# Expert rows weighted on their way out of PSUM and added into a token table in DRAM by the scatter

### Which function is being tuned?

```python
def moe_ffn(h, w_router, b_router, w_gate_up, b_gate_up, w_down, b_down):
    logits = jnp.dot(hf, w_router) + b_router
    top_logit, top_e = lax.top_k(logits, TOP_K)          # 4 of 32 experts per token
    weights = jax.nn.softmax(top_logit, axis=-1)
    ...
    def expert_block(args):
        xb, e = args
        gu = xb @ w_gate_up[e] + b_gate_up[e]
        gate = jnp.minimum(gu[:, :D_FF], SWIGLU_LIMIT)
        up = jnp.clip(gu[:, D_FF:], -SWIGLU_LIMIT, SWIGLU_LIMIT)
        act = (up + 1.0) * gate * jax.nn.sigmoid(SWIGLU_ALPHA * gate)
        return act @ w_down[e] + b_down[e]
    ys = lax.map(expert_block, (xs, block_e)).reshape(n_rows, D)
    return jnp.zeros((n_tok, D), h.dtype).at[row_tok].add(ys * row_w[:, None])

# reference(): one layer, 512 tokens of 1024 float32
h = rms_norm(x, g_norm_mix) * (1.0 + sc1) + sh1
x = x + gt1 * token_mixer(h, ...)
h = rms_norm(x, g_norm_ffn) * (1.0 + sc2) + sh2
x = x + gt2 * moe_ffn(h, ...)
return rms_norm(x, g_final)
```

### Which lines change?

ScalarE multiplies each row by its routing weight as it copies a tile from PSUM to `Y`. The scatter adds the rows into `acc`, a table in DRAM with one row per token and 128 spare rows for empty slots; no slot is skipped any more. GpSimd zeroes the table ahead of the routed part. The weights of the slots come out of the same matmul that makes the slot tables, split in a high and a low part, so the routing has three tables instead of two. In the loop, the landing of the scatter is awaited after the next tile's gather has been issued. The tail reads 512 rows instead of 2,048 and has no weighting left. Left out below are the addresses, the semaphores' names and the constants.

```diff
@@ -99,7 +99,7 @@
           w_gate_up, b_gate_up, w_down, b_down, g_final, onehot, masks, out):
     band_dram = nc.dram_tensor("band_dram", (12, P, BAND), F32, kind="Internal").ap()
     h2_dram = nc.dram_tensor("h2_dram", (T, D), F32, kind="Internal").ap()
-    ys = nc.dram_tensor("ys", (T * TOPK, D), F32, kind="Internal").ap()
+    acc = nc.dram_tensor("acc", (T + P, D), F32, kind="Internal").ap()
     ctx = ExitStack()
     with ctx:
...
@@ -397,6 +402,7 @@
             for t in range(NT):
                 if t == NT - 1:
                     sp.wait_ge(wout_done, NT)
+                    sp.wait_ge(y_added, 16)
                     for k in range(RING):
                         load_gu(0, k, k)
                 sp.wait_ge(xn_ready, NT + t + 1)
@@ -423,10 +429,9 @@
                 load_dn(e, (GU + q) % RING, q)
             sp.wait_ge(pe_chunk, last_tile * CHUNKS + CHUNKS)
             sp.dma_start(GF[:], rep(g_final, D)).then_inc(misc_in, 16)
-            sp.wait_ge(y_stored, last_tile * 16 + 16)
+            sp.wait_ge(y_added, last_tile * 16 + 32)
             for t in range(NT):
-                sp.dma_start(GR[:, t], ys[t * P * TOPK:(t + 1) * P * TOPK, :].rearrange("(p j) d -> p j d", j=TOPK)
-                             ).then_inc(rows_in[t], 16)
+                sp.dma_start(AC2[:, t, :], acc[t * P:(t + 1) * P, :]).then_inc(rows_in[t], 16)
             for t in range(NT):
                 sp.wait_ge(final_ready, t + 1)
                 sp.dma_start(out_v[:, t, :], AC2[:, t, :]).then_inc(stored, 16)
@@ -651,7 +656,7 @@
             pe.wait_ge(slots_placed, 1)
             for n in range(NT * TOPK):
-                mm = pe.matmul(PS[:, 6, 0:96], SLOTS[:, n, :], WHO[:, n].rearrange("p a i -> p (a i)"),
+                mm = pe.matmul(PS[:, 6, 0:144], SLOTS[:, n, :], WHO[:, n].rearrange("p a i -> p (a i)"),
                                start=(n == 0), stop=(n == NT * TOPK - 1))
             mm.then_inc(slots_ready, 1)
...
@@ -896,7 +900,8 @@
             def keep_y(i):
                 act.wait_ge(pe_chunk, i * CHUNKS + (GU + CHUNKS))
                 act.wait_ge(y_free, i + 1)
-                act.activation(Y[:], PSF[:, 6 * 512:8 * 512], ACT.Copy).then_inc(y_kept, 1)
+                act.wait_ge(weight_ready, i + 1)
+                act.activation(Y[:], PSF[:, 6 * 512:8 * 512], ACT.Copy, scale=WC[:, 0:1]).then_inc(y_kept, 1)
             for s in range(3):
                 hi(0, s - GU)
@@ -921,16 +926,10 @@
             keep_turned(i + 1)
             act.wait_ge(pe_chunk, i * CHUNKS + CHUNKS)
             act.wait_ge(y_free, i + 1)
-            act.activation(Y[:], PSF[:, 6 * 512:8 * 512], ACT.Copy).then_inc(y_kept, 1)
-
-            def weigh(t):
-                act.wait_ge(rows_in[t], 16)
-                act.activation(AC2[:, t, :], GR[:, t, 0, :], ACT.Copy, scale=WJ[:, t, 0:1]).then_inc(first_ready, 1)
-
-            weigh(0)
+            act.wait_ge(weight_ready, i + 1)
+            act.activation(Y[:], PSF[:, 6 * 512:8 * 512], ACT.Copy, scale=WC[:, 0:1]).then_inc(y_kept, 1)
+
             for t in range(NT):
-                if t + 1 < NT:
-                    weigh(t + 1)
                 act.wait_ge(sum_ready, t + 1)
                 act.activation(FJ[:, t, :], AC2[:, t, :], ACT.Square,
                                accum_out=ss[:, t:t + 1]).then_inc(squares, 1)
@@ -1200,7 +1199,12 @@
                 last = v.tensor_scalar(SLOTS[:, n, :], IOTA[:], MA[:, n:n + 1], None, ALU.is_equal)
             step(last)
             v.tensor_tensor(WHO[:, :, 0, :], INT[:], TOKV[:].unsqueeze(2).broadcast_to([P, NC, 48]), ALU.mult)
-            v.tensor_tensor(WHO[:, :, 1, :], INT[:], ROWV[:].unsqueeze(2).broadcast_to([P, NC, 48]), ALU.mult
+            for t in range(NT):
+                last = v.tensor_tensor(WTS[:, t * TOPK:(t + 1) * TOPK, :], INT[:, t * TOPK:(t + 1) * TOPK, :],
+                                       WJ[:, t, 0:TOPK].unsqueeze(2).broadcast_to([P, TOPK, 48]), ALU.mult)
+            step(last)
+            step(v.tensor_copy(WHO[:, :, 1, :], WTS[:]))
+            v.tensor_tensor(WHO[:, :, 2, :], WTS[:], WHO[:, :, 1, :].bitcast(F32), ALU.subtract
                             ).then_inc(slots_placed, 1)
             step(v.tensor_tensor(TT, IOTA48.unsqueeze(2).broadcast_to([1, 48, E]), tend[0:1].unsqueeze(1).broadcast_to([1, 48, E]), ALU.is_ge))
@@ -1209,9 +1213,13 @@
             v.tensor_scalar(LAST[0:1, 0:1], tend[0:1, E - 1:E], -1.0, None, ALU.add).then_inc(routed, 1)
             v.wait_ge(slots_ready, 1)
-            step(v.tensor_scalar(EMPTY[:], PS[:, 6, 48:96], 0.0, float(2 * T * TOPK), ALU.is_equal, ALU.mult))
-            v.tensor_tensor(TOKF[:, 0, :], PS[:, 6, 0:48], EMPTY[:], ALU.add)
-            v.scalar_tensor_tensor(out=TOKF[:, 1, :], in0=PS[:, 6, 48:96], scalar=-1.0, in1=EMPTY[:],
+            v.tensor_scalar(EMPTY[:], PS[:, 6, 0:48], 0.0, float(2 * T), ALU.is_equal, ALU.mult)
+            v.tensor_scalar(EROW[:], PS[:, 6, 0:48], 0.0, SPARE[:, 0:1], ALU.is_equal, ALU.mult)
+            step(v.tensor_copy(SLOTW[:], PS[:, 6, 48:96]))
+            v.tensor_tensor(SLOTW[:], SLOTW[:], PS[:, 6, 96:144], ALU.add)
+            v.scalar_tensor_tensor(out=TOKF[:, 0, :], in0=PS[:, 6, 0:48], scalar=-1.0, in1=EMPTY[:],
+                                   op0=ALU.add, op1=ALU.add)
+            v.scalar_tensor_tensor(out=TOKF[:, 1, :], in0=PS[:, 6, 0:48], scalar=-1.0, in1=EROW[:],
                                    op0=ALU.add, op1=ALU.add).then_inc(tables_ready, 1)
@@ -1277,10 +1285,6 @@
             for t in range(NT):
                 v.wait_ge(rows_in[t], 16)
-                v.wait_ge(first_ready, t + 1)
-                for j in range(1, TOPK):
-                    step(v.scalar_tensor_tensor(out=AC2[:, t, :], in0=GR[:, t, j, :], scalar=WJ[:, t, j:j + 1],
-                                                in1=AC2[:, t, :], op0=ALU.mult, op1=ALU.add))
                 v.tensor_tensor(AC2[:, t, :], AC2[:, t, :], ROW["gt2"][:], ALU.mult).then_inc(gated_sum, 1)
                 if t >= 1:
                     finish(t - 1)
@@ -1335,6 +1339,10 @@
                 second(u)
             g.wait_ge(set_free, len(UNITS))
+            g.wait_ge(mod_used, 4 + 16)
+            step(g.memset(ZERO[:], 0.0))
+            g.dma_start(acc.rearrange("(t p) d -> p t d", p=P), ZERO[:].unsqueeze(1).broadcast_to([P, NT + 1, D])
+                        ).then_inc(y_added, 16)
             g.iota(IOTAE, pattern=[[1, E]], base=0, channel_multiplier=0, allow_small_or_imprecise_dtypes=True)
             g.iota(IOTA48, pattern=[[1, 48]], base=0, channel_multiplier=0, allow_small_or_imprecise_dtypes=True)
             step(g.iota(IOTA[:], pattern=[[1, P]], base=0, channel_multiplier=0, allow_small_or_imprecise_dtypes=True))
...
@@ -1365,11 +1373,12 @@
             def scatter(i):
                 g.wait_ge(y_kept, i + 2)
+                g.tensor_copy(WC[:, 0:1], SLOTW[:, bass.ds(i + 1, 1)]).then_inc(weight_ready, 1)
                 g.tensor_copy(ROWC[:, 0:1], TOKF[:, 1, bass.ds(i, 1)]).then_inc(row_step, 1)
                 g.wait_ge(h2_out, 16 * NT)
                 g.wait_ge(row_step, i + 2)
-                g.indirect_dma_start(ys, bass.IndirectOffsetOnAxis(ap=ROWC[:, 0:1], axis=0), Y[:], None,
-                                     bounds_check=T * TOPK - 1, oob_is_err=False).then_inc(y_stored, 16)
+                g.indirect_dma_start(acc, bass.IndirectOffsetOnAxis(ap=ROWC[:, 0:1], axis=0), Y[:], None,
+                                     compute_op=ALU.add).then_inc(y_added, 16)
             def selector(e):
                 g.tensor_copy(SEL[:], ID2[:, bass.ds(e, 1)].broadcast_to([P, P])).then_inc(sel_ready, 1)
@@ -1389,6 +1398,7 @@
             step(g.memset(XG[:], 0.0))
             g.wait_ge(tables_ready, 1)
             g.sem_inc(row_step, 1)
+            g.tensor_copy(WC[:, 0:1], SLOTW[:, 0:1]).then_inc(weight_ready, 1)
             step(g.tensor_copy(TOKC[:, 0:1], TOKF[:, 0, 0:1]))
             g.wait_ge(h2_out, 16 * NT)
             gather(0, None)
@@ -1401,11 +1411,13 @@
                 e = g.value_load(TILE_E[0:1, bass.ds(i + 1, 1)], min_val=0, max_val=E - 1)
                 g.wait_ge(sel_used, i + 1)
                 selector(e)
+                g.wait_ge(y_added, i * 16 + 16)
+                g.sem_inc(y_free, 1)
                 gated(i + 2)
                 scatter(i)
-                g.wait_ge(y_stored, i * 16 + 16)
-                g.sem_inc(y_free, 1)
             i = last_tile
+            g.wait_ge(y_added, i * 16 + 16)
+            g.sem_inc(y_free, 1)
             scatter(i)
             g.wait_ge(gathered, last_tile * 16 + 32)
```

More of the change, by code:

```diff
@@ L156, in build @@
         TOKF = at("TOKF", 190, [P, 2, 48])
+        SLOTW = at("SLOTW", 190.625, [P, 48])
+        SPARE = at("SPARE", 190.8125, [P, 1])
+        WC = at("WC", 190.84375, [P, 1])
         TOKC = at("TOKC", 190.5, [P, 2], I32)
@@ L160, in build @@
         TOKV = at("TOKV", 192.5, [P, NT * TOPK])
```

(17 more changed lines are left out.)

### Where does the old version spend its time?

How to read it: one execution, slowest core, us unless ns; L and a number is a source line. 1 busy time by engine, 2 the same in 40 slices (tenths; PEclk the granted TensorE clock), 3 DMA queues, 4 the chain that set the end, 5 groups by cost and what they waited for, 6 DMA issues and landing times.

```text
span 1774.1 us, 19989 instructions
## 1 busy us (share of the span) xinstructions
PE 1552.8 (88%) x6670; PEld 1199.8 (68%) x6670; DVE 1422.3 (80%) x1055; ACT 991.5 (56%) x781; POOL 551.1 (31%) x275
## 2 busy tenths in 40 slices
PE   2499878679658999999999999999999999999960
PEld 1345534344447888888888888788888888888850
DVE  3412556666567999999999999999999999999957
ACT  1032121230046777777777777777777777777732
POOL 1000000010012434354435444454434434443422
PEclk7599878889769999999999999999999999999985
DMA  8801222320457899989999999988999899999925
GB/s 220 321 7 48 95 95 95 146 61 40 166 180 290 340 355 379 378 348 351 371 377 367 357 368 370 369 339 347 353 379 363 341 367 375 369 345 366 374 108 224
DMA packets 117111, 494.21 MB, mean 279 GB/s; under 512 B 14511, under 2 KB 34139, under 8 KB 82721
## 3 DMA queue, kind: packets, MB, share of 16 engines
q1 hardware_dynamic: 105772, 474.70, 69.3%
q0 software_dynamic: 9648, 16.80, 2.5%
q10 hardware_dynamic: 1668, 2.43, 1.0%
HBM read 488.11 MB, written 23.86 MB: 289 GB/s over the span
## 4 chain that ended last, share of the span: by engine, by line
PE 71%; DMA 12%; DVE 9%; issue 3%; POOL 2%; ACT 2%; POOLq 0%; SPq 0%; DVEq 0%; ACTq 0%
PE PS L672 29%; PE PS L684 20%; DMA XG<-h_dram,TOKC 5%; DMA ys<-Y,ROWC 5%; PE PS L476 5%; PE PS L630 3%; PE PS L482 2%; DMA MB<-in_w_mod 2%; PE PS L529 2%; PE PS L663 2%; PE PS L571 1%; DVE GT L981 1%; PE PS L705 1%; PE PS L691 1%; PE PS L541 1%
## 5 line engine op out<-in xcount | busy, mean ns | idle before, releaser
L1225 DVE TENSOR_TENSOR WL<-RINGB,WH 128x2048 fp32r<-128x2048 f32 x396 | 992.8, 2542 | 67.9 <-ACT WH L882 66.5
L882 ACT ACTIVATE WH<-RINGB 128x2048 fp32r<-128x2048 f32 x396 | 756.4, 1919 | 309.7 <-PE PS L672 211.2
L672 PE MATMUL PS<-WH,XH 128*128 128x512 f32 x1056 | 416.0, 394 | 7.9 <-DVE XL L1244 7.9
L672 PE MATMUL PS<-WL,XH 128*128 128x512 f32 x1056 | 412.8, 391 | 0.0
L672 PE MATMUL PS<-WH,XL 128*128 128x512 f32 x1056 | 412.5, 391 | 0.0
L1381 POOL TENSOR_TENSOR UC<-UC,GC 128x1024 f32<-128x1024 f32 x33 | 144.5, 4380 | 349.4 <-DVE UC L1234 339.2
L672 PEld LDWEIGHTS PS<-WH,XH 128*128 128x128 f32 x1056 | 199.5, 189 | 48.9 <-issue 5.8
L672 PEld LDWEIGHTS PS<-WL,XH 128*128 128x128 f32 x1056 | 199.2, 189 | 41.8
L672 PEld LDWEIGHTS PS<-WH,XL 128*128 128x128 f32 x1056 | 199.7, 189 | 40.4
L684 PE MATMUL PS<-WH,AH 128*128 128x512 f32 x528 | 209.4, 397 | 6.0 <-DVE AL L1239 6.0
L684 PE MATMUL PS<-WL,AH 128*128 128x512 f32 x528 | 206.4, 391 | 0.0
(11 more groups left out here) (240 smaller groups left out, 1456.8 us busy)
## 6 DMA issues: line engine op xcount, KB each, us to landing
RINGB<-in_w_gate_up SPq DMA_DIRECT2D x264, 1024.0 KB, 7.3
RINGB<-in_w_down SPq DMA_DIRECT2D x132, 1024.0 KB, 7.5
MB<-in_w_mod SPq DMA_DIRECT2D x16, 1024.0 KB, 5.2
WIN<-in_w_in SPq DMA_DIRECT2D x3, 3072.0 KB, 26.7
MB<-in_w_mod SPq DMA_DIRECT2D x4, 2048.0 KB, 21.6
GR<-ys SPq DMA_DIRECT2D x4, 2048.0 KB, 14.7
WOUT<-in_w_out SPq DMA_DIRECT2D x1, 4096.0 KB, 12.6
band_dram<-BANDS ACTq DMA_DIRECT2D x1, 2304.0 KB
```

The source lines that it names most:

```text
L672: mm = pe.matmul(PS[:, 2 + g, :], xs[:, k, :], ws[:, b, g * 512:(g + 1) * 512], start=(k == 0 and n == 0), stop=False, skip_group_check=True)
L882: act.activation(WH[:, b, :], RINGB[:, slot, :], ACT.Copy).then_inc(hi_done, 1)
L1225: v.tensor_tensor(WL[:, b, :], RINGB[:, slot, :], WH[:, b, :].bitcast(F32), ALU.subtract).then_inc(lo_done, 1)
```

### How long did it take before?

| what | value |
|---|---|
| time, median of 3 runs | 1767.08 us (1765.9 to 1768.94) |
| the profiled execution's own time | 1775.8 us |
| its span | 1774.1 us |
| TensorE busy | 1552.8 us, 88% of the span |
| VectorE, ScalarE, GpSimd busy | 1422.3, 991.5, 551.1 us |
| TensorE busy from 900 to 1100 us, granted clock | 197.45 of 200 us, 1.00 |
| DMA engines busy from 900 to 1100 us | 0.93, 362 GB/s |
| between two scatters in the middle (1054.16 and 1090.99 us) | 36.8 us |
| a 1 MB weight chunk, issue to landing, median | 7.3 us |
| last scatter issued | 1723.55 us |
| weighting of the first row, ScalarE, mean of 4 | 1140 ns |
| residual addition, GpSimd, mean of 4 | 2566 ns |

### What was predicted before the run?

The prediction took TensorE to pace the routed loop. Its terms, -17 us for the tail, -4 for the loop and +3 for the routing, sum to -18, from 1767 to about 1749 us; it predicted 1750 us, range 1738 to 1780.

### What happened to the run time?

The edit saved 0.83% of the run time.

The changed kernel takes 1753.39 us (median of 4 runs, 1752.61 to 1755.31), the kernel before 1767.69 us (median of 4, 1765.9 to 1768.94): a ratio of 0.9917 with a 95% interval of 0.9903 to 0.9931, 14.3 us less. The profiled execution of after has a span of 1751.5 us, against 1774.1 us before. That is 22.6 us less, more than the medians give, because the profiled execution of before lay 8 us above its median.

A forecast was written before the change was run, and what follows sets the result against it.

The forecast's parts named there:

- The tail gives 17 us: Tail: a shorter read and no scaled additions or first weighting save 20 us, less some 3 us for the last scatter.
- The last scatter gets 3 us slower: Tail: the last scatter, 3.20 us before, takes some 3 us more, as it carries all 128 rows and adds.
- GpSimd's residual additions become the pace of the tail: Tail: GpSimd's residual additions then set the pace, and its idle 6.22 us ahead of the last one may stay.
- The loop gives about 4 us: Middle of the routed loop: scatter and gather overlap instead of standing in series, giving back about 4 us in all.
- The longer tables cost 3 us: Routing, ahead of the first gather: four small products, a copy and a subtraction replace one 0.87 us product, adding 3 us.
- The way to end slower: Loop: a scatter landing in 20 us or more instead of 9.77 delays the gather; about 1850 us, chance of slower 0.17.

### Why was the prediction right?

The measured cause: the shorter tail. With the short tail alone (one row per token read, no weighting) the kernel before took 1747.84 us instead of 1768.38, 20.5 us less; with the new order alone it took 1767.32 us, no difference that can be measured, as its loop became 4.8 us shorter and the way to its first gather about as much longer by a small transfer that it needed. The whole change takes 14.3 us off, because the tail gives back 2.9 us to the adding scatter and the routing 7.4 us, while the loop gains 4.5 to 8 us. The prediction said 1750 us with a range of 1738 to 1780, and the kernel took 1753.39 us.

- **The tail gives 17 us.** Right: 52.8 us became 35.4 us. The read of one row per token was put at 3.5 us and took 3.54 us.
- **The last scatter gets 3 us slower, because it carries all 128 rows and adds.** The size was right (3.20 to 6.16 us), the reason only in part. With all 128 rows overwritten instead of added it lands in 3.31 us, so nearly all of it is the adding. The rows were hardly put to the test there: this scatter moved 0.43 MB before and 0.52 MB with all 128 rows, so only about a fifth of the tile was empty.
- **GpSimd's residual additions become the pace of the tail, and its idle 6.22 us ahead of the last one may stay.** Both missed. The idle time became 2.26 us: the three additions per 128 tokens on VectorE that filled it (3.9 us) are gone, and what is left is VectorE's norm of the tokens before and the gate. GpSimd still waits for VectorE ahead of its last two additions, 3.12 and 2.29 us. The tail's sum came out all the same, because it took off all twelve of VectorE's additions, those in the idle time among them, and so didn't use the claim that this time stays.
- **The loop gives about 4 us, as TensorE waited for gathers only 5.5 us in it.** The mechanism was right, the term a little small: all these waits vanished and the loop shrank by 7.9 us between the two profiles, by 4.5 us against the other profile of the old loop (1205.9 us). The waits are less than the gain in both: in that other profile TensorE waited for only 2.0 us after the first gather. Part of the rest is that the transposes behind a wait take 1.09 us instead of 0.87, so a tile with a wait of 0.80 us took 36.8 us instead of 35.8. The products behind such short waits stayed at 10.9 us.
- **The longer tables cost 3 us.** This is the term that was mis-sized: the stretch to the first matmul grew by 7.4 us. VectorE's products added 1.8 us, less than the 3 us put in. The other 5.6 us were not in the sum at all. GpSimd copies the first tile's weight ahead of the first gather, which took 2.2 us; moving this copy behind the gather gave the 2.2 us back. The copy of the indices now starts behind VectorE's first subtraction of a weight chunk and took 2.27 us instead of 0.20; with the tables short again and the weight's copy gone it was still slow (2.19 us), as it missed by 0.14 us. The gather itself landed in 8.70 us instead of 7.41; the next weight chunks were issued 3.1 us ahead of it (498.50 and 501.60 us), before 1.3 us behind it (501.39 and 500.11). In the two profiles where the chunks came behind the gather it landed in 7.14 and 7.41 us, in the six where they came ahead of it in 7.67 to 9.70 us. How far ahead doesn't order them (0.9 us ahead: 7.67, 8.47 and 9.70 us; 3.1 us ahead: 8.70 to 8.89), and no run moved it by itself, so this cause is not shown.

On the slow copies the Trainium skill, "SBUF — State Buffer", section "Who interferes with whom", says that a VectorE instruction with two inputs in SBUF contends with a GpSimd instruction that reads SBUF, and that the order of issue decides who blocks. This case's traces agree: 0.18 us when GpSimd starts 0.01 us ahead of VectorE's two-input subtraction, 2.19 to 2.28 us when it starts 0.06 to 0.14 us after it.

- **The way to end slower: an adding scatter that lands in 20 us or more makes the gather late.** It didn't come to that; it lands in 11.9 us. The margin is thin all the same. The gather shown was issued at 1095.55 us, and with its median landing of 9.4 us it is there at about 1105 us, 5 us before the transposes at 1109.93. With the old order put back into the changed kernel this margin was gone, and it took 1882.53 us, 129 us more. That needed no landing of 20 us: the gather was late in every second tile, where the scatter ahead of it had taken 10.7 to 12.3 us.

The forecast was 3.4 us too low: the routing cost 4.4 us more than was put in, and the loop's gain (4.5 us instead of 4) and the tail's (17.4 us instead of 17) gave a little of that back.

### What carries over to other kernels?

The share of DMA in the chain that ended last is no price for taking it away. Here 12% of the span was DMA, mostly scatters and gathers; taking them out of the loop's chain gave 4.5 to 8 us, because TensorE's work of 35.8 us per tile lay just beneath. Ask how long the engine that sets the pace really waited. Then count what stands serially ahead of the loop's first instruction and behind its last: there nearly every microsecond counted (3.8 us of the 4.3 that the stretch ahead of the first product lost), even that of a copy of one column, and there the change won (tail) and lost (first gather). When an experiment needs an extra instruction to keep its counts right, put it where nothing waits for it, or read the stretch and not the total.

### What did the runs show that was not expected?

- Adding in DRAM costs little to issue and more to land. For 128 rows of 4 KB GpSimd's instruction takes 1.59 us instead of 0.99 in the tail, and the rows land in 6.16 us instead of 3.31 without the weight stream, and in 11.9 us instead of 9.7 (medians) under it.
- A late gather comes in every second tile, not in each. In the changed kernel with the old order the scatter issued at 1068.84 us lands in 11.8 us, and the gather behind it keeps TensorE waiting for 4.12 us; the next scatter lands in 7.0 us and its gather is in time, and the one after is late again. Why the landings alternate stays open.
- A copy of 128 numbers on GpSimd takes 0.18 us or 2.2 us, by whether it starts 0.01 us before or 0.14 us after a VectorE instruction of about 2.2 us with two inputs in SBUF. Started 1.29 us after, it takes 1.04 us: it ends with that instruction.
